# Projection low parts moved to VectorE among the convolution steps, and the merged sum turned block by block between branch and output products

## The chip, the cores and the metric

The kernel runs on one core of one Trainium2 chip. The metric is the device time of one execution in microseconds (us). A core has TensorE (PE, with its weight loads as PEld), VectorE (DVE), ScalarE (ACT), GpSimd (POOL) and the SyncE queue (SP), each with its own instruction stream. They are tied together by counting semaphores.

## What is computed

Two layers on a residual stream h of 256 tokens by 1024 channels. Cut to what matters here:

```python
proj = x @ w_in                      # aq, ak, av, dq, dk, dv, dz, dab, pu, gates
o_attn  = windowed_gqa(aq, ak, av, ...)
o_delta = delta_branch(dq, dk, dv, dz, a, b, ...)    # 5-tap conv + silu on dq, dk, dv, then chunked scans
o_pool  = pool_branch(pu, ...)
up = einsum('bsnc,ncd->bsnd', [o_attn, o_delta, o_pool], w_branch)
merged = sum_n(sigmoid(gates)[n] * up[n])
h = layer_norm(alpha * h + merged @ w_out)
h = layer_norm(alpha * h + ffn(h))   # layer 0: dense SwiGLU; layer 1: top-2 of 8 experts
```

## The kernel before

**Products in three matmuls.** Most products are made in fp32r: each operand is split into a high part (ACT copies it with rounding) and a low part (the rest, one subtraction), and PE adds high x high, high x low and low x high. A part of a weight is 128 x 1024 numbers: one ACT copy (`high(n)`, `mix_high(n)`) and one subtraction (`low(n)`, `mix_low(n)`).

**Projection stage (P1).** 25 parts in the order of `P1_PARTS`: dk 0 to 3, dq 4 to 7, dv 8 to 11, kvab 12, q 13 to 16, z 17 to 20, pu 21 to 24. I call PE's work on part n "tile n" (24 matmuls of 256 columns each up to part 16). Its high part lies in one of four buffers (`HI_BUFS`), so `high(n)` waits until tile n-4 is done. The subtractions are shared out: of parts 0 to 20, DVE takes the odd ones and 0 and 20 in layer 0 (`P1_LOW_V`), POOL the rest (`P1_LOW_P`, `low` at L805); in layer 1 POOL has parts 0 and 1 too, and issues them during the layer norm that ends layer 0. Between its subtractions DVE runs the convolution: six blocks of ten instructions (two TENSOR_SCALAR at L2031, eight SCALAR_TENSOR_TENSOR at L2028), one block behind each of `low(5)`, `low(7)`, ... `low(15)`. ACT takes tiles out of PSUM (`evac`, L1650) and applies silu to each block of convolution results. In layer 0, POOL's queue also has, behind its nine subtractions, four copies that build the attention bias table `strip` (L824). They wait for `rows_out` and read DRAM.

**Scan stage.** The delta scans are many 64 x 64 matmuls with waits between them. `fill(phase)` puts fp32 gate products (`ring,hT`, 128 x 512) into them, in numbers from `FILLS`, 96 in all; what is not placed follows in "rest".

**Branch and output stage.** Three branches (a = 0, 1, 2) give four output blocks each, j = 0 to 3 (token tile T = j % 2, column half hf = j // 2). DVE multiplies each by its gate (`merge(k)`, k = 4a + j), and POOL adds k = 4 to 11 into `merged` (L918, semaphore `mrg`). Then PE transposes `merged` into banks 0 to 3 (L1478, 16 transposes of 128 x 128), ACT and DVE split the results into `hTh` and `hTl`, and the output product follows in banks 4 to 7.

Of the kernel before, what the change touches and what calls it, by code (L numbers as in the profile page):

```python
# [14 lines left out]
F32 = mybir.dt.float32  # L15
# [64 lines left out]
FILLS += [(f"{what}{lev}_0", n) for lev in range(1, LEVELS) for what, n in (("y", 1), ("u", 2))]  # L80
FILLS += [("grow", 5), ("x0_2", 2), ("x0_3", 1)]
FILLS += [(f"{what}{lev}_1", n) for lev in range(1, LEVELS) for what, n in (("y", 1), ("u", 2))]
FILLS += [("sa2", 1), ("sb2", 2), ("sa3", 1)]
# [101 lines left out]
def build(nc, A, out):  # L185
    es = ExitStack()
    with es:
# [209 lines left out]

        def mix_low_at(l, n):

            return len(P1_LOW_V[l]) + 2 + n + 1 + (2 if n >= 4 else 0)  # L400

        OD_LOW = [len(v) + 2 + 4 + 2 for v in P1_LOW_V]

# [157 lines left out]
        pads = lsem("pads")  # L561
        p1_high, p1_low_v, p1_low_p, p1_used = (lsem(n) for n in ("p1_high", "p1_low_v", "p1_low_p", "p1_used"))
        conv_st = lsem("conv_st")
# [216 lines left out]
        def _(pool):  # L780
            g = nc.gpsimd
            for l in range(DEPTH):
# [18 lines left out]
                if l < 1:  # L801
                    params(0)
                def low(n):
                    pool.wait_ge(p1_high, n + 1)
                    g.tensor_tensor(p1_part(w_lo, n), p1_part(slot, n), p1_hi(n).bitcast(F32), ALU.subtract).then_inc(p1_low_p, 1)  # L805

                if l < 1:
# [4 lines left out]
                    pool.dma_start(A["rows"], bias_rows.rearrange("h (a n) -> h a n", a=1).to_broadcast([QH, COPIES, 512])).then_inc(rows_out, 16)  # L812
                for n in P1_LOW_P[l][:2 * l]:
                    low(n)
                pool.dma_start(poolw, A["pool_w"][l:l + 1].rearrange("a g c d -> c (a g) d")).then_inc(poolw_in, 16)
                for n in P1_LOW_P[l][2 * l:9 + 2 * l]:
                    low(n)
                if l < 1:
# [153 lines left out]
        def _(pe):  # L972
# [9 lines left out]
            for l in range(DEPTH):  # L982
# [31 lines left out]
                def p1_halves(n):  # L1014

                    loaded(ring, *P1_PARTS[n])
                    if n in P1_LOW_V[l]:
                        pe.wait_ge(p1_low_v, P1_LOW_V[l].index(n) + 1)
                    else:
                        pe.wait_ge(p1_low_p, P1_LOW_P[l].index(n) + 1)  # L1020
                    return p1_hi(n), p1_part(w_lo, n)
# [400 lines left out]
                def mix_weights(n):  # L1422

                    loaded(ring, MIX_PARTS[n][0])
                    pe.wait_ge(p1_low_v, mix_low_at(l, n))
                    return mix_hi(n), mix_part(w_lo, n)
# [6 lines left out]
                def branch_part(a, k, xh, xl):  # L1433

                    hi, lo = mix_weights(4 * a + k)
                    for j in range(4):
                        hf, T = j // 2, j % 2
                        if a == 1 and k == 0 and j == 0:
                            pe.wait_ge(gate_raw, 12)
                            pe.wait_ge(ot_ev, 2)  # L1440
                            pe.wait_ge(p1_low_v, OD_LOW[l])
# [7 lines left out]
                pe.wait_ge(o_done, 4)  # L1449
                pe.wait_ge(p1_low_v, len(P1_LOW_V[l]) + 1)  # L1450
                for k in range(2):
# [20 lines left out]

                pe.wait_ge(mrg, 8)
                for i in (0, 2, 1, 3):
                    T, kq = i // 2, i % 2
                    for j in range(4):
                        k = 4 * kq + j
                        last = t.transpose(ps[i][:, j * P:j * P + P], merged[:, T, k * P:k * P + P], ident)  # L1478
                    last.then_inc(mt_mm, 1)

                def out_part(hf, T, s, k2):
                    hi, lo = mix_weights(12 + 4 * hf + s)
                    k = 2 * s + k2
                    c, tok = slice(k2 * 512, k2 * 512 + 512), slice(T * P, T * P + P)
                    return three(ps[4 + 2 * hf + T][:, :], hTh[:, k, tok], hTl[:, k, tok], hi[:, c], lo[:, c], k == 0, k == KT - 1)

                for s in range(4):
                    if s % 2 == 0:
                        pe.wait_ge(mt_d, s + 2)
                    for T in range(NT):  # L1490
# [4 lines left out]
                    if s < 3:  # L1495
                        last.then_inc(p1_mm, 1)
                for T in range(NT):
                    for s in range(4):
# [149 lines left out]
        def _(act):  # L1648
# [5 lines left out]
            for l in range(DEPTH):  # L1654
# [64 lines left out]
                for u in range(21):  # L1719
# [3 lines left out]
                    elif 17 <= u:  # L1723
                        high(u)
                    if u >= 4 and u % 2 == 0 and (u - 4) // 2 < 6:
                        silu((u - 4) // 2)

# [206 lines left out]
                sigmoid(10, 2)  # L1934
                for n in range(7, 15):
                    mix_high(n)
                for i in (0, 2, 1, 3):
                    act.wait_ge(mt_mm, (1, 3, 2, 4)[i])
                    f(hTh[:, 4 * (i % 2):4 * (i % 2) + 4, (i // 2) * P:(i // 2) * P + P],
                      ps[i][:, :].rearrange("p (j q) -> p j q", j=4)).then_inc(mt_a, 1)  # L1940
                for n in range(15, 20):
                    mix_high(n)
# [78 lines left out]
        def _(dve):  # L2021
# [22 lines left out]
            for l in range(DEPTH):  # L2044
# [21 lines left out]
                turned_lo(xTl, xTh, 0)  # L2066
                for n in (0, 1, 3)[2 * l:]:
                    low(n)
# [5 lines left out]

                for j in range(6):
                    low(2 * j + 5)
                    dve.wait_ge(p1_ev, 2 * j + 2)
                    for tap in range(CONV):
                        for q in range(2):
                            t = 2 * j + q  # L2080
                            o = (kT, qT, vT)[t // 4][:, t % 4, :]
                            w = convw[:, CONV * t + tap:CONV * t + tap + 1]
                            src = convin[:, t, tap:tap + SEQ]
                            if tap == 0:
                                ts(o, src, w, None, ALU.mult).then_inc(conv_st, 1)
                            else:
                                dve.wait_ge(conv_st, 10 * j + 2 * tap + q - 1)
                                stt(o, src, w, o, ALU.mult, ALU.add).then_inc(conv_st, 1)
                low(17)
                low(19)  # L2090
                dve.wait_ge(consts_in, 16)
# [238 lines left out]
                for k in range(4, 8):  # L2330
                    merge(k)
                mix_low(12)
                for k in range(8, 12):
                    merge(k)
                mix_low(13)
                mix_low(14)
                for i in (0, 2, 1, 3):
# [3 lines left out]
                    tt(hTl[:, kq, c], ps[i][:, :].rearrange("p (j q) -> p j q", j=4), hTh[:, kq, c].bitcast(F32), ALU.subtract).then_inc(mt_d, 1)  # L2341
                for n in range(15, 20):
# [29 lines left out]
                for hf in range(2):  # L2372
                    for T in range(NT):
                        dve.wait_ge(out_mm, 2 * hf + T + 1)
                        residual(T, hf, 4 + 2 * hf + T, res1)
                        dve.wait_ge(res1, 2 * hf + T + 1)
# [216 lines left out]
```

## Time and profile before

| | us |
|---|---|
| median of 3 runs | 1921.31 (1918.61 to 1924.26) |
| the profiled execution, its own time | 1918.87 |
| its span | 1917.3 |
| PE busy in it | 1807.3 (94%) |
| DVE busy | 1398.8 (73%) |
| ACT busy | 1163.3 (61%) |
| POOL busy | 243.8 (13%) |

The profile page gives the busy time of each engine, the span in 40 slices, and a chain of waits that ended last. PE holds 87% of that chain. Layer 0's mixing lasts to about 362 us, its dense part to about 555 us, layer 1's mixing to about 912 us, and the experts fill the rest. In the traces a row is: start, duration, engine, line, operation, output <- inputs, shape, count, and in brackets the idle time before it with what ended it.

### The profile page before, as it was taken

Reading aid. Unit: us, or ns where it says so; the run is one execution under the profiler, and the core shown is the slowest. Engines: PE = TensorE matmul, PEld = TensorE weight load, DVE = VectorE, ACT = ScalarE, POOL = GpSimd, SP = SyncE. Lnnn points to the kernel's source line nnn. Section 1 sums busy time; section 2 is a strip of 40 time slices with the busy share of each in tenths; the row PEclk is TensorE's granted clock in tenths of the full one; section 3 lists DMA queues with packets and bytes.
Section 4 is the critical chain, followed back from the end, with each engine's and each line's share of the span. In section 5 each row is a group of like instructions: output and inputs, shape, how many; then the busy total and the mean of one; then the engine's idle time right before and its main releaser. Section 6 shows DMA issues by size and latency. Waiting matters only on the chain.

```text
span 1917.3 us, 35742 instructions
## 1 busy us (share of the span) xinstructions
PE 1807.3 (94%) x14160; PEld 1461.2 (76%) x14160; DVE 1398.8 (73%) x1598; ACT 1163.3 (61%) x1428; POOL 243.8 (13%) x207
## 2 busy tenths in 40 slices
PE   7999899899969999899899999999999999999993
PEld 6866557799969766567688888888888888888882
DVE  5744436655568534346799999999999899998996
ACT  4562216344434742242678888888888888888873
POOL 3304322300024113303100000000000000000001
PEclk9999999999989999999899999999999999999997
DMA  7531126865243312058699999999999999999972
GB/s 268 170 144 47 47 90 266 312 270 217 90 162 147 140 45 74 20 198 333 250 380 361 396 372 376 382 364 391 376 377 380 367 393 375 378 378 363 392 298 77
DMA packets 43912, 501.67 MB, mean 262 GB/s; under 512 B 5224, under 2 KB 5768, under 8 KB 15264
## 3 DMA queue, kind: packets, MB, share of 16 engines
q1 hardware_dynamic: 34512, 467.94, 63.1%
q0 software_dynamic: 9296, 32.20, 4.8%
q8 instruction: 83, 1.36, 0.3%
q14 instruction: 21, 0.17, 0.0%
HBM read 479.67 MB, written 20.45 MB: 261 GB/s over the span
## 4 chain that ended last, share of the span: by engine, by line
PE 87%; DVE 6%; issue 2%; ACT 2%; DMA 2%; POOL 0%; SPq 0%; ACTq 0%; DVEq 0%; POOLq 0%
PE ps L976 85%; DVE M L2028 2%; PE ps L1606 1%; DMA ring<-in_w_in 1%; DVE h L2028 1%; DVE lo_ring L2025 1%; DVE M L2031 1%; ACT M L1650 1%; ACT w_hi L1650 0%; PE ps L1638 0%; DVE lnst L2350 0%; PE ps L1173 0%; PE ps L1478 0%; DMA strip<-yrows,row_of 0%; DVE M L2025 0%
## 5 line engine op out<-in xcount | busy, mean ns | idle before, releaser
L2025 DVE TENSOR_TENSOR lo_ring<-ring,w_hi 128x1024 fp32r<-128x1024 f32 x388 | 462.2, 1223 | 42.0 <-ACT w_hi L1650 22.5
L1650 ACT ACTIVATE w_hi<-ring 128x1024 fp32r<-128x1024 f32 x388 | 402.4, 1058 | 71.9 <-PE ps L976 65.1
L2025 DVE TENSOR_TENSOR lo_extra<-M,w_hi 128x1024 fp32r<-128x1024 f32 x288 | 344.9, 1223 | 23.2 <-ACT w_hi L1650 6.1
L976 PE MATMUL ps<-w_hi,xgh 128*128 128x512 f32 x896 | 355.2, 396 | 4.3 <-DVE lo_ring L2025 2.2
L976 PE MATMUL ps<-w_hi,xgl 128*128 128x512 f32 x896 | 349.7, 390 | 0.0
L1650 ACT ACTIVATE w_hi<-M 128x1024 fp32r<-128x1024 f32 x288 | 300.7, 1059 | 50.3 <-PE ps L976 50.3
L1650 ACT ACTIVATE M<-ps 128x512 f32<-128x512 f32 (+3 forms) x254 | 135.6, 544 | 268.9 <-PE ps L976 253.0
L976 PE MATMUL ps<-lo_ring,xgh 128*128 128x512 f32 x576 | 224.3, 389 | 0.0
L976 PEld LDWEIGHTS ps<-w_hi,xgh 128*128 128x128 f32 x896 | 168.2, 188 | 42.4 <-DVE lo_ring L2025 7.2
L976 PE MATMUL ps<-ring,hT 128*128 128x512 f32 (+2 forms) x512 | 198.8, 531 | 0.3 <-issue 0.3
L976 PEld LDWEIGHTS ps<-w_hi,xgl 128*128 128x128 f32 x896 | 168.2, 188 | 36.0
L976 PEld LDWEIGHTS ps<-M 64*64 64x64 f32 (+3 forms) x4370 | 96.4, 138 | 61.6 <-issue 52.1
L2025 DVE TENSOR_TENSOR M<-M,ps 128x512 f32<-128x512 f32 (+1 forms) x140 | 82.1, 603 | 82.8 <-PE ps L976 50.2
L976 PE MATMUL ps<-w_hi,ath 128*128 128x512 f32 x448 | 139.4, 392 | 0.0
L976 PE MATMUL ps<-w_hi,atl 128*128 128x512 f32 x448 | 138.1, 390 | 0.0
L976 PEld LDWEIGHTS ps<-ring,hT 128*128 128x128 f32 x512 | 83.1, 191 | 68.9 <-issue 64.7
L976 PE MATMUL ps<-M 64*64 64x64 f32 (+3 forms) x4370 | 113.7, 230 | 16.6 <-issue 8.3
L976 PE MATMUL ps<-lo_extra,xgh 128*128 128x512 f32 x320 | 124.6, 389 | 0.0
L976 PEld LDWEIGHTS ps<-lo_ring,xgh 128*128 128x128 f32 x576 | 108.2, 188 | 21.4
L947 POOL DMA_DIRECT2D yrows<-M x8 | 4.3, 537 | 939.4 <-ACT M L1650 939.4
L976 PE MATMUL ps<-hTh,dw_hi 128*128 128x256 f32 x352 | 100.4, 285 | 3.0 <-DVE lo_extra L2025 3.0
L976 PE MATMUL ps<-hTl,dw_hi 128*128 128x256 f32 x352 | 100.4, 285 | 0.0
(228 smaller groups left out, 3138.3 us busy)
## 6 DMA issues: line engine op xcount, KB each, us to landing
ring<-in_moe_wg SPq DMA_DIRECT2D x41, 2048.0 KB, 9.0
ring<-in_moe_wu SPq DMA_DIRECT2D x32, 2048.0 KB, 9.4
M<-in_moe_wd SPq DMA_DIRECT2D x32, 2048.0 KB, 9.2
M<-in_moe_wu SPq DMA_DIRECT2D x24, 2048.0 KB, 9.8
ring<-in_moe_wd SPq DMA_DIRECT2D x24, 2048.0 KB, 9.7
ring<-in_w_in SPq DMA_DIRECT2D x22, 2048.0 KB, 7.6
M<-in_moe_wg SPq DMA_DIRECT2D x16, 2048.0 KB, 9.4
ring<-in_ffn_w SPq DMA_DIRECT2D x9, 2048.0 KB, 9.3
```

The source lines that it names most:

```text
L947: pool.dma_start(A["yrows"][bass.ds(p * CAP, CAP), :], y[0:CAP, :]).then_inc(y_out, 16)
L976: return t.matmul(o, a, b, start=start, stop=stop, skip_group_check=shared)
L1606: last = t.transpose(ps[6][:, j * CAP:j * CAP + CAP], ae[0:CAP, b % 2, j * P:j * P + P], ident[0:CAP, 0:CAP])
L1650: return nc.scalar.activation(o, i, func, **kw)
L2025: return v.tensor_tensor(o, a, b, op)
L2028: return v.scalar_tensor_tensor(out=o, in0=a, scalar=s, in1=b, op0=op0, op1=op1)
L2031: return v.tensor_scalar(o, a, s1, s2, op0, op1) if op1 is not None else v.tensor_scalar(o, a, s1, None, op0)
```

## The change

1. All low parts of the projection are made by DVE, in both layers. The order on DVE becomes `low(0..3)`, the four copies to `hT`, then for n = 4 to 19 `low(n)`, and behind each odd n up to eight convolution instructions (60 in all). ACT's silu moves to the units 5, 8, 11, 14, 17, 20.
2. POOL has no subtraction in P1 any more. In layer 0 its four `strip` copies then stand right behind the copies before them.
3. One fill more in `grow` and one more in `y1_1`, two fewer in "rest"; `scan_state(1)` stands behind the fills of `u2_1` instead of ahead of them.
4. The transposes of `merged` go to banks 4 to 7, in four groups of four: block 0 behind branch product j = 2, blocks 2 and 1 behind j = 3, block 3 between the first output products. The output product goes to banks 0 to 3, and its first half is cut in two by token tile. ACT's and DVE's steps follow that order, with `mix_low(13)` ahead of `merge(8)`.

```diff
-        P1_LOW_V = [[0] + [n for n in range(len(P1_PARTS)) if n % 2 or n >= 20]]
-        P1_LOW_V.append(P1_LOW_V[0][2:])
-        P1_LOW_P = [[n for n in range(len(P1_PARTS)) if n not in v] for v in P1_LOW_V]
+        P1_LOWS = len(P1_PARTS)
...
-FILLS += [("grow", 5), ("x0_2", 2), ("x0_3", 1)]
+FILLS += [("grow", 6), ("x0_2", 2), ("x0_3", 1)]
...
                     if lev == 2:
+                        fill(f"u{lev}_1")
                         scan_state(1)
+                        continue
...
-                for n in P1_LOW_P[l][2 * l:9 + 2 * l]:
-                    low(n)
...
+                for n in range(4, 20):
+                    low(n)
+                    if n % 2:
+                        for i in range(8 * (n // 2 - 2), min(60, 8 * (n // 2 - 1))):
+                            conv(i)
...
+                def turn_merged(i):
+                    T, kq = i // 2, i % 2
+                    pe.wait_ge(up_ev, 4 + i + 1)
+                    pe.wait_ge(mrg, 4 + 2 * kq + T + 1)
+                    for j in range(4):
+                        k = 4 * kq + j
+                        last = t.transpose(ps[4 + i][:, j * P:j * P + P], merged[:, T, k * P:k * P + P], ident)
+                    last.then_inc(mt_mm, 1)
...
+                    if j == 2:
+                        turn_merged(0)
+                turn_merged(2)
+                turn_merged(1)
...
+                for T in range(NT):
+                    pe.wait_ge(mt_d, T + 1)
+                    pe.wait_ge(up_ev, 8 + T + 1)
+                    for s in range(2):
+                        for k2 in range(2):
+                            last = out_part(0, T, s, k2)
+                    if T == 0:
+                        turn_merged(3)
...
+                mix_low(12)
+                mix_low(13)
+                for k in range(8, 11):
+                    merge(k)
+                merged_low(0)
+                merge(11)
+                merged_low(2)
+                merged_low(1)
+                mix_low(14)
+                merged_low(3)
```

DVE in P1 of layer 0, before (`lo_ring<-ring,p_hi` is a subtraction, `M<-M,convw` the convolution):

```order
L2070 COPY hT<-ps 128x4x128 x4
L2025 TENSOR_TENSOR lo_ring<-ring,p_hi_64 128x1024
L2031 TENSOR_SCALAR M<-M,convw 128x256 x2
L2028 SCALAR_TENSOR_TENSOR M<-M,convw 128x256 x8
L2025 TENSOR_TENSOR lo_ring<-ring,p_hi_66 128x1024
L2031 TENSOR_SCALAR M<-M,convw 128x256 x2
L2028 SCALAR_TENSOR_TENSOR M<-M,convw 128x256 x8
```

The same place now:

```order
L2083 COPY hT<-ps 128x4x128 x4
L2038 TENSOR_TENSOR lo_ring<-ring,p_hi_63 128x1024
L2038 TENSOR_TENSOR lo_ring<-ring,p_hi_64 128x1024
L2044 TENSOR_SCALAR M<-M,convw 128x256 x2
L2041 SCALAR_TENSOR_TENSOR M<-M,convw 128x256 x6
L2038 TENSOR_TENSOR lo_ring<-ring,p_hi_65 128x1024
L2038 TENSOR_TENSOR lo_ring<-ring,p_hi_66 128x1024
L2041 SCALAR_TENSOR_TENSOR M<-M,convw 128x256 x2
L2044 TENSOR_SCALAR M<-M,convw 128x256 x2
L2041 SCALAR_TENSOR_TENSOR M<-M,convw 128x256 x4
```

Two subtractions stand together, and eight convolution instructions follow instead of ten.

POOL at the start of layer 0, before (one row stands for each of the nine subtractions; two are shown):

```order
L812 DMA rows<-M 256x1x512
L815 DMA M<-in_pool_w 128x4x128
L805 ISA
L805 TENSOR_TENSOR lo_ring<-ring,p_hi_65 128x1024
L805 TENSOR_TENSOR lo_ring<-ring,p_hi_63 128x1024
```

Now:

```order
L804 DMA router<-in_router_w 128x8x8
L806 DMA rows<-M 256x1x512
L807 DMA M<-in_pool_w 128x4x128
L814 DMA strip<-rows 32x8x384 x4
L821 ISA
```

The `strip` copies have moved ahead to the first place behind the weights of the pool branch.

PE where the branch products end, before, with what each row waits for (`oDl` is the low part of the delta branch, `hTh` and `hTl` after L1478 the two parts of `merged`):

```order
L976 MATMUL ps<-mix_hi_68,oDl 128x512
L1478 MATMUL ps<-cst,M 128x128 x16
L976 MATMUL ps<-xTl,hTh 128x512
L976 MATMUL ps<-lo_ring,hTh 128x512
L976 MATMUL ps<-xTl,hTl 128x512
```

And now, from the end of branch product j = 3 (the first group of four stands twelve matmuls ahead of it, behind j = 2):

```order
L966 MATMUL ps<-mix_hi_68,oDl 128x512
L1458 MATMUL ps<-cst,M 128x128 x8
L966 MATMUL ps<-xTl,hTh 128x512
L966 MATMUL ps<-lo_ring,hTh 128x512
...
L966 MATMUL ps<-mix_hi_69,hTl 128x512
L1458 MATMUL ps<-cst,M 128x128 x4
```

The sixteen transposes in a row have become 4, 8 and 4, with branch or output products between.

## Rows read from the trace of the kernel before

**Rows 1.** Chain of waits, layer 0, P1: start, us, what.

```profile
48.11 2.68 DVE M L2031 x2
50.79 5.30 DVE M L2028 x8
57.37 2.84 PE ps L976 x17
```

**Rows 2.** Timeline of DVE, layer 0, P1.

```profile
57.15 0.60 DVE L2031 TENSOR_SCALAR M<-M,convw 128x256 f32<-128x256 f32 x2
57.67 3.24 DVE L2028 SCALAR_TENSOR_TENSOR M<-M,convw 128x256 f32<-128x256 f32 x8
60.84 1.21 DVE L2025 TENSOR_TENSOR lo_ring<-ring,p_hi 128x1024 fp32r<-128x1024 f32 x1
```

**Rows 3.** Timeline of POOL, layer 0, P1.

```profile
50.85 2.58 POOL L805 TENSOR_TENSOR lo_ring<-ring,p_hi 128x1024 fp32r<-128x1024 f32 x1 [0.48 <-ACT p_hi L1650]
...
82.93 2.35 POOL L824 DMA_DIRECT2D strip<-rows  x4
```

**Rows 4.** Timeline of ACT, layer 0: high part 4, evacuations, gate product.

```profile
29.55 1.06 ACT L1650 ACTIVATE p_hi<-ring 128x1024 fp32r<-128x1024 f32 x1 [3.57 <-DMA ring<-in_w_in]
...
34.67 0.39 ACT L1650 ACTIVATE M<-ps 128x256 f32<-128x256 f32 x1 [1.49 <-PE ps L976]
...
37.50 0.39 ACT L1650 ACTIVATE M<-ps 128x256 f32<-128x256 f32 x1 [1.50 <-PE ps L976]
...
279.70 0.60 ACT L1650 ACTIVATE ring<-ps 128x512 f32<-128x512 f32 x1 [6.27 <-PE ps L976]
```

**Rows 5.** DMA view: the z load issued at 84.84, then two earlier loads.

```profile
ring<-in_w_in SPq DMA_DIRECT2D x1, 2048.0 KB, 13.6
...
ring<-in_w_in SPq DMA_DIRECT2D x2, 2048.0 KB, 7.8
```

**Rows 6.** DMA view, 90 to 92 us: queue, packets, MB, share of the engines.

```profile
q1 hardware_dynamic: 31, 0.51, 86.2%
q0 software_dynamic: 30, 0.13, 19.1%
```

**Rows 7.** Timeline of PE: matmuls with the idle time before them.

```profile
27.22 0.35 PE L976 MATMUL ps<-xTh,p_hi 128*128 128x256 f32 x1 [3.01 <-POOL lo_ring L805]
...
209.08 0.33 PE L976 MATMUL ps<-cst,M 64*64 64x64 f32 x4 [0.54 <-issue]
...
219.29 0.30 PE L976 MATMUL ps<-M 64*64 64x64 f32 x5 [1.17 <-DVE M L2186]
...
231.80 0.21 PE L976 MATMUL ps<-M 64*64 64x64 f32 x1 [1.96 <-issue]
...
330.74 0.33 PE L1478 MATMUL ps<-cst,M 128*128 128x128 f32 x1 [3.03 <-POOL M L918]
...
606.81 0.36 PE L976 MATMUL ps<-xTh,p_hi 128*128 128x256 f32 x1 [0.49 <-DVE lo_ring L2025]
```

**Rows 8.** Stretches: us, PE, PEld, DVE, ACT, POOL busy, PEclk, DMA share, GB/s.

```profile
28.00:31.00 3.00, 3.00 (x17) 3.00 (x16) 2.55 (x5) 1.45 (x3) 0.31 (x1) 0.50 0.98 406
...
332.00:334.00 2.00, 2.00 (x9) 1.53 (x8) 1.89 (x3) 1.65 (x5) 0.00 (x0) 0.50 0.98 418
```

**Rows 9.** Chain of waits, end of layer 0's last layer norm.

```profile
560.25 1.20 DVE h L2028
...
561.56 4.59 DVE h L2028 x2
...
566.23 3.20 DVE h L2028
```

**Rows 10.** Timeline of DVE, branch products of layer 0.

```profile
320.80 1.59 DVE L2025 TENSOR_TENSOR lo_ring<-ring,xTl 128x1024 fp32r<-128x1024 f32 x1
...
327.74 0.69 DVE L2025 TENSOR_TENSOR M<-ps,M 128x512 f32<-128x512 f32 x1 [2.08 <-PE ps L976]
```

**Rows 11.** Timeline of POOL, the adds into the merged sum, layer 0.

```profile
317.52 9.78 POOL L918 TENSOR_TENSOR M<-M 128x512 f32<-128x512 f32 x7 [15.42 <-DVE M L2025]
```

More of the change, by code:

```diff
@@ L80 @@
 FILLS += [(f"{what}{lev}_0", n) for lev in range(1, LEVELS) for what, n in (("y", 1), ("u", 2))]
-FILLS += [("grow", 5), ("x0_2", 2), ("x0_3", 1)]
-FILLS += [(f"{what}{lev}_1", n) for lev in range(1, LEVELS) for what, n in (("y", 1), ("u", 2))]
+FILLS += [("grow", 6), ("x0_2", 2), ("x0_3", 1)]
+FILLS += [(f"{what}{lev}_1", n + (lev == 1 and what == "y")) for lev in range(1, LEVELS) for what, n in (("y", 1), ("u", 2))]
 FILLS += [("sa2", 1), ("sb2", 2), ("sa3", 1)]
@@ L396, in mix_hi, with mix_low_at @@
             return mix_bufs[MIX_HI[n]]
-        def mix_low_at(l, n):
-            return len(P1_LOW_V[l]) + 2 + n + 1 + (2 if n >= 4 else 0)
-        OD_LOW = [len(v) + 2 + 4 + 2 for v in P1_LOW_V]
+        def mix_low_at(n):
+            return P1_LOWS + 2 + n + 1 + (2 if n >= 4 else 0)
+        OD_LOW = P1_LOWS + 2 + 4 + 2
         def w_lo(s):
@@ L561, in build @@
         pads = lsem("pads")
-        p1_high, p1_low_v, p1_low_p, p1_used = (lsem(n) for n in ("p1_high", "p1_low_v", "p1_low_p", "p1_used"))
+        p1_high, p1_low_v, p1_used = (lsem(n) for n in ("p1_high", "p1_low_v", "p1_used"))
         conv_st = lsem("conv_st")
@@ L1016, in p1_halves @@
                     loaded(ring, *P1_PARTS[n])
[L1017 to L1020, printed above, removed]
+                    pe.wait_ge(p1_low_v, n + 1)
                     return p1_hi(n), p1_part(w_lo, n)
@@ L1424, in mix_weights @@
                     loaded(ring, MIX_PARTS[n][0])
-                    pe.wait_ge(p1_low_v, mix_low_at(l, n))
+                    pe.wait_ge(p1_low_v, mix_low_at(n))
                     return mix_hi(n), mix_part(w_lo, n)
@@ L1449, in _ @@
                 pe.wait_ge(o_done, 4)
-                pe.wait_ge(p1_low_v, len(P1_LOW_V[l]) + 1)
+                pe.wait_ge(p1_low_v, P1_LOWS + 1)
                 for k in range(2):
@@ L1471, in _ @@
                     last.then_inc(up_mm, 1)
[L1473 to L1479, printed above, removed]
+                    if j == 2:
+                        turn_merged(0)
+                turn_merged(2)
+                turn_merged(1)
                 def out_part(hf, T, s, k2):
@@ L1484, in out_part @@
                     c, tok = slice(k2 * 512, k2 * 512 + 512), slice(T * P, T * P + P)
[L1485 to L1489, printed above, removed]
+                    return three(ps[2 * hf + T][:, :], hTh[:, k, tok], hTl[:, k, tok], hi[:, c], lo[:, c], k == 0, k == KT - 1)
+                for T in range(NT):
[4 more added lines that the diff above has]
+                            last = out_part(0, T, s, k2)
+                        if T:
+                            last.then_inc(p1_mm, 1)
+                    if T == 0:
+                        turn_merged(3)
+                pe.wait_ge(mt_d, 4)
+                for s in range(2, 4):
                     for T in range(NT):
@@ L1496, in _ @@
                         last.then_inc(p1_mm, 1)
+                pe.wait_ge(up_ev, 12)
                 for T in range(NT):
@@ L1724, in _ @@
                         high(u)
-                    if u >= 4 and u % 2 == 0 and (u - 4) // 2 < 6:
-                        silu((u - 4) // 2)
+                    if u >= 5 and u % 3 == 2:
+                        silu((u - 5) // 3)
                 act.wait_ge(consts_in, 16)
@@ L1934, in _, with merged_high @@
                 sigmoid(10, 2)
-                for n in range(7, 15):
-                    mix_high(n)
-                for i in (0, 2, 1, 3):
+                def merged_high(i):
                     act.wait_ge(mt_mm, (1, 3, 2, 4)[i])
                     f(hTh[:, 4 * (i % 2):4 * (i % 2) + 4, (i // 2) * P:(i // 2) * P + P],
-                      ps[i][:, :].rearrange("p (j q) -> p j q", j=4)).then_inc(mt_a, 1)
-                for n in range(15, 20):
+                      ps[4 + i][:, :].rearrange("p (j q) -> p j q", j=4)).then_inc(mt_a, 1)
+                for n in range(7, 14):
+                    mix_high(n)
+                merged_high(0)
+                mix_high(14)
+                merged_high(2)
+                merged_high(1)
+                mix_high(15)
+                merged_high(3)
+                for n in range(16, 20):
                     mix_high(n)
@@ L2066, in _ @@
                 turned_lo(xTl, xTh, 0)
-                for n in (0, 1, 3)[2 * l:]:
+                for n in range(4):
                     low(n)
@@ L2073, in _, with conv @@
                 dve.wait_ge(pads, 2)
[L2075 to L2090, printed above, removed]
+                def conv(i):
+                    j, tap, q = i // 10, i % 10 // 2, i % 2
+                    t = 2 * j + q
+                    o = (kT, qT, vT)[t // 4][:, t % 4, :]
+                    w = convw[:, CONV * t + tap:CONV * t + tap + 1]
+                    src = convin[:, t, tap:tap + SEQ]
+                    if tap == 0:
+                        dve.wait_ge(p1_ev, 2 * j + 2)
+                        ts(o, src, w, None, ALU.mult).then_inc(conv_st, 1)
+                    else:
+                        dve.wait_ge(conv_st, 10 * j + 2 * tap + q - 1)
+                        stt(o, src, w, o, ALU.mult, ALU.add).then_inc(conv_st, 1)
+                for n in range(4, 20):
[3 more added lines that the diff above has]
+                            conv(i)
                 dve.wait_ge(consts_in, 16)
@@ L2331, in _, with merged_low @@
                     merge(k)
[L2332 to L2337, printed above, removed]
+                def merged_low(i):
                     dve.wait_ge(mt_a, (1, 3, 2, 4)[i])
```

11 lines of the change are left out of this document (3 added, 8 removed).

## The prediction

> **What bounds the kernel now.** I read four things in this order: the chain of waits, the pauses of TensorE, the engine that ends each pause, and the granted clock behind it. PE carries the chain nearly everywhere, so an edit is worth what it takes from PE's pauses, from the stretches in which PE works at its lower clock, or from the places where the chain leaves PE. The change touches five such places; the dense part and the experts it leaves alone.
>
> In P1 of layer 0 the chain runs over DVE until 57.37, where PE starts tile 11 [rows 1]. The reader should compare two convolution blocks of the same ten instructions: 2.68 + 5.30 = 8.0 us in the chain [rows 1] against 3.7 us a few microseconds later (57.15 to 60.84) [rows 2]. The slow one lies beside a POOL subtraction of 2.58 us [rows 3], and so, wholly or in half, do two others in layer 0 and four in layer 1. The surplus of 4.3 us in a slow block splits into 2.1 on the two TENSOR_SCALAR and 2.1 on the eight others, each about the length of one POOL instruction: the two engines do not share, they wait for each other. At the end of layer 0 the same shows in the layer norm: a pass over h costs 1.20 us, but the three that lie beside POOL's `low(0)` and `low(1)` of layer 1 cost 4.59 + 3.20 [rows 9].
>
> **Part 1a, layer 0, P1 (gain).** Alone, a subtraction costs 1.13 us on DVE (1.21 less the 0.08 by which rows overlap) and ten convolution instructions 3.69, so 0.37 each [rows 2]. A pair of subtractions with eight of them is 2.26 + 2.95 = 5.2 us. PE needs 37.50 - 34.67 = 2.83 us per tile [rows 4], 5.66 for the two tiles that the pair feeds. So DVE, now with all the subtractions, is just the faster of the two, and the chain should go back to PE. The start is set by the load of dq: its high part can only begin at 29.55, behind a DMA wait [rows 4], and ends at 30.6. Here the moved `strip` copies (4 x 384 KB) count. Before, they were issued at 82.93 [rows 3]; now POOL reaches them at about 22 us (their wait is for a copy issued at 6.5 that lands 15 us later), in the middle of the first weight loads. No row shows them there. Bounds: beside them a 2 MB load took 13.6 us, otherwise 7.8 [rows 5]; dq had some 5.5 us to go, so up to 5.5 x 13.6/7.8 - 5.5 = 4.1 us of delay, and nothing if they go behind. The nearer row is that of two busy queues: as many packets each, 31 and 30, but 19% of the engines' time for the small ones [rows 6]; 5.5 x 0.19/0.81 = 1.3 us. I take 1.3: high(4) ends at 31.9, low(4) at 33.1, tile 4 starts there, and tiles follow at 2.83 us, since DVE gets ahead at 0.45 us per pair. Tile 11 starts at 33.1 + 7 x 2.83 = 52.9 instead of 57.37: 4.5 us. The pause ahead of tile 2, 3.01 us on POOL [rows 7], shrinks to 1.7 but that is inside this sum, since dq's load ends later. PE's clock was at its lower level from 28.0 to 31.4 (0.50 in [rows 8]) and again for as long after 57.4; one such stretch costs 1.7 us. The second loses its pause. The pause before tile 4, 1.5 us, may bring one of its own; I book 0.5 of the 1.7. **Layer 0 P1: -5.0, bounds -1.5 (load 4.1 late and the clock down) to -7.5.**
>
> **Part 1b, start of layer 1 (gain).** The three passes over h fall from 7.79 to 3.6 us [rows 9]: 4.2 less. Against it, `low(0)` was ready before the turned h and now stands behind it on DVE: +1.2. Then two pauses of PE, 0.49 [rows 7] and 0.45, go with the slow blocks. From tile 4 on DVE waits only for high parts, one behind each tile. **-4.2 + 1.2 - 0.9 = -3.9, bounds -2.5 to -4.8.**
>
> **Part 2, the fills (gain).** A gate product costs (6.27 + 0.60)/8 = 0.86 us [rows 4]. The one in `y1_1` goes into a pause of 1.17 on DVE in either layer [rows 7]: 0.86 each. The one in `grow` meets a pause of 0.54 in layer 0 [rows 7] and 0.13 in layer 1. What is placed is missing from "rest": together **-2.4**. Moving `scan_state(1)` behind two fills may fill a pause of 1.96 with no releaser [rows 7]; such pauses stand at nearly equal counts of small matmuls, so I expect it to come back one group later and book 0, bounds -1.7 and +1.7.
>
> **Part 3, the merged sum (gain, twice).** Before, PE stood 3.03 us until POOL's last add was done [rows 7], and then worked at half clock (0.50 in [rows 8]) for 3.4 us, a loss of 1.7. Now only the first group of transposes has little cover. Branch product j = 2 ends at 324.95 (one j is 2.08 + 0.69 = 2.77 us, the last ended at 327.7) [rows 10]. Add k = 8 must be done. DVE reaches merge(8) later than before, as `mix_low(13)` now stands ahead of it: `mix_low(12)` took 1.59 us beside the adds [rows 10], so merge(8) starts near 323.9, and its add takes 1.24 to 1.40 (seven in 9.78) [rows 11]: 325.8. PE waits 0.85. Blocks 2 and 1 have their adds by 328.4, when j = 3 still runs (to 329.1); the last add ends by 332 at the latest, while PE is in the first output products (to 333); `merged_low(0)` and `mix_low(13)` are long done. So one pause of 0.85 for one of 3.03: -2.2, and I expect the clock to stay up behind so short a pause: -1.7. **-3.9 per layer, -7.8 together, bounds -1 and -4.6 per layer.** DVE and ACT have the same work and wait for PE in the output product as before.
>
> The Trainium skill speaks to this place (SBUF — State Buffer, "SBUF: two separate sides"): VectorE with two SBUF operands and GpSimd take an exclusive lock for a whole instruction. The row for `mix_low(12)` is dearer by 0.38 us only, not by a whole add; by the rule at its full price merge(8) would be some 0.8 us later, and the sum smaller by 1.6.
>
> **The sum.** -5.0 - 3.9 - 2.4 + 0 - 7.8 = -19.1 us. Against the profiled execution's own 1918.87 that is 1899.8; it lies 2.4 below the median of the runs shown, 1921.31, so as a median 1902.2.
>
> **Rivals.**
>
> *B, the strip copies take the first loads' time.* For: rows 5, and all loads stand on full queues there. Against: rows 6. Price: dq 4.1 late, and the clock falls behind a pause of 4 us: gain of layer 0 P1 1.5 instead of 5.0, total -15.6, 1905.7. The Trainium skill has a rule for it (DMA: Bandwidth & Descriptors, "Queues, rings and completion order"): an engine goes from queue to queue packet by packet, whatever their size. The trace agrees, 31 to 30.
>
> *C, the merged sum stays late.* Each of the four groups waits for an add, and adds are stretched by DVE's work (2.2 us for the last). If the pauses add up to 2 us and the clock falls anyway, 1.0 instead of 3.9 per layer remains: -13.3, 1908.0. For: the adds are a serial row on the slowest engine. Against: only the first lies close.
>
> *D, more.* The load is not delayed, the clock stays up in P1, and the pause at `scan_state(1)` goes: -19.1 - 2.5 - 1.7 - 1.7 = -25, 1896.3.
>
> *E, slower: DVE becomes the bound of P1.* If the slow blocks were not POOL's doing, the pair would cost 2.26 + 2.68 + 6 x 0.66 = 8.9 us for 5.66 us of PE's work. Four pairs lie ahead of tile 12; with 8.9 each, tile 12 would end at 71.6 instead of 64.7 in layer 0 and 4.8 late in layer 1, and with the other 10.2 gained the result is +1.5, 1922.8; it turns at a pair of 8.7 us. Against: the fast block [rows 2], with the same code.
>
> **Chances.** A (the sum) 0.60, B 0.15, C 0.13, D 0.08, E 0.04. The range takes in A with its bounds, B, most of C and D: 1894 to 1910. A measurement of this kernel can tell 0.3%, 5.8 us, from no change. Faster by more than that: all of A, B, C and D but what lies above 1915.5, 0.92; within 0.3%: 0.06; slower by more: 0.02, the far end of E.
>
> **What would show it.** In the profile after: no POOL subtraction in P1, the convolution instructions all at 0.37; PE without pause from tile 4 to tile 12, tile 11 starting near 53 us; the high part 4 starting near 30.9 instead of 29.55 (B: 33.6); the last passes of the layer norm at 1.2 each, layer 1's tile 0 near 3 us sooner after them; a pause of about 1 us at the first group of L1458 and granted clock 1.00 behind it (C: 0.50). The prediction is wrong if PE waits for `lo_ring` between tiles 5 and 16, if the load of dq comes later than 34, or if the scan's pauses grow.

## The result, and the profile after

| | us |
|---|---|
| before, median of 4 runs (1916.19 to 1924.26) | 1919.96 |
| after, median of 4 runs (1896.40 to 1902.71) | 1898.15 |
| ratio, 95% interval | 0.9898 [0.9881, 0.9915] |
| profiled execution after: its own time, its span | 1897.02, 1895.4 |
| the same kernel measured again in a later session, ratio | 1902.00, 0.9929 [0.9913, 0.9946] |

The forecast was 1902.2, between 1894 and 1910, so the total came out as written. The ratio is not the plain quotient of the two medians, which is 0.9886. The steps did not all come out as written. By the means over all kernels tried, given below, the fills gave almost twice their upper bound, and two terms lie a few tenths of a us under their lower bound, which is less than those stages vary. That the total hit is in part luck: errors of opposite sign cancelled.

Part 4 of the page after, the chain by engine, with the busy times of part 1:

```profile
PE 1798.4 (95%) x14160; PEld 1456.3 (77%) x14160; DVE 1389.7 (73%) x1618; ACT 1163.5 (61%) x1428; POOL 181.6 (10%) x187
...
PE 90%; DVE 3%; issue 2%; ACT 2%; DMA 1%; POOL 1%; SPq 0%; ACTq 0%; DVEq 0%; POOLq 0%
```

POOL lost its 20 subtractions (243.8 to 181.6 us). VectorE took them over and is still busy for less time than before, 1389.7 in place of 1398.8.

**P1 of layer 0**, which answers to [rows 1 to 4] and [rows 7]. Timeline of POOL of the kernel after:

```profile
21.60 2.34 POOL L814 DMA_DIRECT2D strip<-rows  x4 [13.65 <-DMA rows<-M]
```

Timeline of PE of the kernel after, first rows of tiles 2 and 4:

```profile
25.33 0.36 PE L966 MATMUL ps<-xTh,p_hi 128*128 128x256 f32 x1 [2.00 <-DVE lo_ring L2038]
...
34.56 0.36 PE L966 MATMUL ps<-xTh,p_hi 128*128 128x256 f32 x1 [1.79 <-ACT M L1656]
```

Timeline of ACT: evacuation of unit 0, high part 4, evacuation of unit 2:

```profile
25.10 0.37 ACT L1656 ACTIVATE M<-ps 128x256 f32<-128x256 f32 x1
32.00 1.06 ACT L1656 ACTIVATE p_hi<-ring 128x1024 fp32r<-128x1024 f32 x1 [6.53 <-DMA ring<-in_w_in]
...
34.17 0.38 ACT L1656 ACTIVATE M<-ps 128x256 f32<-128x256 f32 x1
```

Timeline of DVE: low parts 4 and 5, then the first eight instructions of the convolution:

```profile
33.19 2.36 DVE L2038 TENSOR_TENSOR lo_ring<-ring,p_hi 128x1024 fp32r<-128x1024 f32 x2 [4.34 <-ACT p_hi L1656]
35.47 0.61 DVE L2044 TENSOR_SCALAR M<-M,convw 128x256 f32<-128x256 f32 x2
35.99 2.45 DVE L2041 SCALAR_TENSOR_TENSOR M<-M,convw 128x256 f32<-128x256 f32 x6
```

High part 4 starts at 32.00. Tile 4 starts at 34.56. The row names ACT as its releaser, but PE waits there only for `low(4)` and for the first evacuation, and that one was done at 25.47. `low(4)` is the first of the two DVE rows from 33.19 and ends near 34.4. The evacuation of unit 2 happens to end at 34.55, so the label follows the latest event and names the wrong engine. From there PE has no pause until 132.68, and the convolution runs at (0.61 + 2.45)/8 = 0.38 us per instruction: the slow blocks of [rows 1] are gone. Yet tile 4 starts no sooner than before: 34.56 against 34.47. Tile 11 starts at 54.77 instead of 57.37, 2.6 us sooner where 4.5 were forecast.

**Start of layer 1**, chain of waits of the kernel after, for [rows 9]:

```profile
552.69 2.49 DVE h L2041 x2
...
555.26 1.29 DVE h L2041
...
559.24 0.69 DVE xTl L2038
559.93 1.14 DVE lo_ring L2038
```

The three passes take 3.8 in place of 7.8 us, and `low(0)` now stands at the end of the chain, as priced.

**The scan**, timeline of PE after, for [rows 7]: the waits at the product in `y1_1` and the pauses behind it.

```profile
216.33 0.80 PE L966 MATMUL ps<-M 64*64 64x64 f32 x36 [0.32 <-DVE M L2201]
...
222.96 0.73 PE L966 MATMUL ps<-cst,M 64*64 64x64 f32 x33 [1.43 <-issue]
232.17 0.45 PE L966 MATMUL ps<-cst,M 64*64 64x64 f32 x11 [1.87 <-issue]
```

**The merged sum**, chain of waits after, for [rows 10, 11]:

```profile
318.42 1.27 POOL M L908
...
319.83 0.63 PE ps L1458 x4
320.46 2.77 PE ps L966 x12
323.23 0.87 PE ps L1458 x8
324.11 2.79 PE ps L966 x12
326.89 0.44 PE ps L1458 x4
```

DVE's timeline ahead of it: `mix_low(12)`, `mix_low(13)`, merge(8) and merge(9):

```profile
313.91 1.59 DVE L2038 TENSOR_TENSOR lo_ring<-ring,xTl 128x1024 fp32r<-128x1024 f32 x1
315.43 2.31 DVE L2038 TENSOR_TENSOR lo_ring<-ring,mix_hi 128x1024 fp32r<-128x1024 f32 x1
317.67 1.28 DVE L2038 TENSOR_TENSOR M<-ps,ring 128x512 f32<-128x512 f32 x2
```

One pause is left, 1.81 us (318.02 to 319.83) ahead of the first group, in place of 3.03. No other group of transposes waits. `mix_low(13)` starts at 315.43, while POOL is still in an add that ends at 316.66; from there to its end are 1.1 us, the length of a subtraction alone. Three stretches of the kernel after; the columns are those of [rows 8]:

```profile
26.00:30.00 4.00, 4.00 (x23) 4.00 (x22) 2.85 (x5) 0.00 (x0) 0.00 (x0) 0.57 1.00 284
...
67.00:71.00 4.00, 4.00 (x22) 4.00 (x22) 0.81 (x1) 0.38 (x2) 0.00 (x0) 0.57 0.39 125
...
322.00:326.00 4.00, 4.00 (x23) 3.38 (x22) 2.35 (x4) 2.35 (x4) 1.48 (x2) 1.00 0.98 422
```

A stretch that reads 0.57 over four microseconds is about 3.4 us at PE's lower clock (half of full speed) and costs 1.7 us. Behind the merged sum it is gone.

### The profile page after: what moved, and what is told of

It reads as the page before. It is cut to its first block, busy times and chain, and to the rows that moved or that the text cites. A ratio compares the mean times of both kernels' runs of the same rounds, so it can differ in the third digit from the quotient of the medians.

```text
span 1895.4 us, 35754 instructions
## 1 busy us (share of the span) xinstructions
PE 1798.4 (95%) x14160; PEld 1456.3 (77%) x14160; DVE 1389.7 (73%) x1618; ACT 1163.5 (61%) x1428; POOL 181.6 (10%) x187
## 4 chain that ended last, share of the span: by engine, by line
PE 90%; DVE 3%; issue 2%; ACT 2%; DMA 1%; POOL 1%; SPq 0%; ACTq 0%; DVEq 0%; POOLq 0%
PE ps L966 87%; PE ps L1612 1%; DMA ring<-in_w_in 1%; DVE h L2041 1%; POOL M L908 1%; ACT M L1656 1%; DVE lo_ring L2038 1%; DVE lo_extra L2038 0%; ACT w_hi L1656 0%; PE ps L1644 0%; DVE lnst L2371 0%; DVE M L2041 0%; PE ps L1160 0%; DMA strip<-yrows,row_of 0%; ACT L1656 0%
## 5 line engine op out<-in xcount | busy, mean ns | idle before, releaser
L2038 DVE TENSOR_TENSOR lo_ring<-ring,w_hi 128x1024 fp32r<-128x1024 f32 x388 | 462.2, 1223 | 42.0 <-ACT w_hi L1656 22.5
L966 PEld LDWEIGHTS ps<-w_hi,atl 128*128 128x128 f32 x448 | 84.1, 188 | 17.6
```

What stands on the lines that cost most here:

```text
L966: return t.matmul(o, a, b, start=start, stop=stop, skip_group_check=shared)
L2038: return v.tensor_tensor(o, a, b, op)
```

## Experiments

**How to read them.** Medians of one kernel differ by up to 4 us between sessions (1898.15 and 1902.00), and the terms in dispute are of that size. So I cut each profiled execution into stages by the same events and compare stage by stage: P1 from PE's first tile to POOL's first product with the norm weights; the scan from there to the end of branch product j = 2; the merged sum from there to the fourth residual row on VectorE; the start of layer 1 from the first turn of h to tile 0. In the kernel after these events stand at 15.87, 100.67, 318.02 and 346.76 in layer 0, and 554.12 and 561.21 at the start of layer 1. Stages in us, layer 0 and layer 1:

| kernel | ratio to before | P1 | scan | merged | start of 1 |
|---|---|---|---|---|---|
| before | 1 | 88.1, 78.2 | 220.9, 223.5 | 31.7, 31.7 | 9.9 |
| fills only | 0.9975 | 87.0, 78.6 | 218.3, 217.9 | 31.6, 31.6 | 9.9 |
| merged only | 0.9989 | 84.6, 77.7 | 218.8, 223.3 | 28.7, 28.7 | 9.9 |
| lows only | 0.9968 | 84.5, 79.2 | 219.9, 222.3 | 31.6, 31.9 | 7.1 |
| after, merged as before | 0.9951 | 84.9, 80.5 | 216.3, 220.0 | 30.9, 30.9 | 7.1 |
| after, fills as before | 0.9954 | 86.1, 79.1 | 220.1, 223.6 | 28.7, 28.7 | 7.1 |
| after, scan_state(1) as before | 0.9926 | 86.4, 78.5 | 217.1, 219.2 | 28.7, 28.7 | 7.1 |
| after | 0.9898 | 84.8, 78.1 | 217.4, 216.7 | 28.7, 28.7 | 7.1 |
| after, again | 0.9929 | 86.4, 78.5 | 216.4, 217.6 | 28.7, 28.7 | 7.0 |
| after, one low on POOL | 0.9926 | 84.7, 79.2 | 217.0, 219.3 | 28.7, 28.7 | 7.1 |
| after, strips late | 0.9890 | 81.1, 79.0 | 217.1, 217.1 | 28.7, 28.7 | 7.1 |
| after, low 13 behind | 0.9903 | 85.9, 77.7 | 217.4, 218.0 | 26.9, 26.9 | 7.1 |
| after, both mends | 0.9882 | 81.3, 78.5 | 217.3, 217.4 | 26.9, 26.9 | 7.1 |
| after, both mends, two more fills | 0.9855 | 81.1, 78.1 | 214.3, 215.8 | 26.9, 26.9 | 7.1 |

The merged sum and the start of layer 1 repeat to 0.1 us wherever their own code and neighbours are the same; P1 and the scan of one code vary by up to 3.5 us. In part this follows the lower-clock stretches, which fall elsewhere in each execution. Eight kernels have the new P1 with early strip copies. The three with one such stretch between tile 4 and the end of P1 in layer 0 take 84.5 to 84.8 us; four of the five with two, or one of double length, take 85.9 to 86.4, the fifth 84.9.

### The parts alone

The low parts alone (with the convolution's order, the spread SiLU and the early strip copies):

```
before.py, with only:
- P1_LOW_V, P1_LOW_P; low(n) on POOL
+ all low(n) on DVE, between them conv(i); silu spread over u
```

> The kernel before with only the first part of the change: all low parts of P1 on VectorE, interleaved with the convolution, SiLU spread, strip copies early. Theory: worth 5.0 + 3.9 = 8.9 us as forecast; the two traces give 4.1 by 132 us and 3.5 between the dense part's end and layer 1's P1, so 7.6 to 8.9 faster than before, about 1911. Rival (the gains need the other parts, as the clock's lower stretches fall elsewhere): 3 us or less.

1910.96 us, 0.9968 [0.9958, 0.9978]: by the ratio 6.1 us less, under the 7.6 to 8.9 expected. P1 of layer 0 shows the reason in the table: 84.5, where the two other kernels with the old P1 have 84.6 and 87.0. The 88.1 of the kernel before, against which I reckoned, was the longest of the three. No run tells the subtractions from the spread SiLU that came with them.

```
before.py, with only:
- ("grow", 5)   + ("grow", 6);   y1_1: 1 product + 1
- scan_state(1) ahead of fill("u2_1")   + behind it
```

> The kernel before with only the fills moved (one more product in grow and y1_1, scan_state(1) behind u2_1). Forecast: 2.4 us less than before. If the places of the fills themselves are worth the 12 us by which the changed kernel with the old fills is slower: 9 to 12 us less. If parts do not add because short pauses and lower-clock stretches fall anew with every shift: anything between 0 and 6 us less, with its own pattern of pauses that nothing releases.

1912.95 us, 0.9975 [0.9963, 0.9987]: 4.8 us less, twice the forecast of 2.4.

```
before.py, with only:
- pe.wait_ge(mrg, 8), then four groups of transposes
+ turn_merged(0) behind j = 2, (2) and (1) behind j = 3, (3) in the output product
```

> The kernel before with only the merged sum turned block by block. Forecast 7.8 us less than before; by the traces' pauses (3.03 to 1.8) and one lower-clock stretch of 1.7 per layer 5.8 us. Rival (the 11 us by which the changed kernel with the old merged part is slower are its own): 9 us or more.

1914.97 us, 0.9989 [0.9976, 1.0001]: 2.1 us less by this, which alone would not be told from nothing. Its stage is 3.0 us shorter in each layer all the same. The profiled execution took 1908.74, the shortest of its runs, which reach to 1920.32: the stage's saving is under the spread of the rest. The three ratios add to 0.9932, beside 0.9929 for the whole in the same session as the last two: within their intervals the parts add up. The first measurement of the whole, 0.9898, lies further off.

### The parts taken out of the changed kernel

```
after.py, with the wait for all eight adds and the transposes as in before.py
```

> The changed kernel with the merged sum turned as before (one wait for all eight adds). Theory: forecast 3.9 per layer, 7.8 us slower than the changed kernel; by the traces 2.9 to 3.0 per layer, 5.9 us (pause 3.03 in place of 1.8, and the lower clock of 1.7 behind it): 1904 to 1906. Rival (only the pauses differ, the clock's stretch moves elsewhere): 2 x 1.2 = 2.4 us.

1908.27, 0.9951 [0.9934, 0.9967]. The nearest neighbour of the same session is the changed kernel with one subtraction on POOL (0.9926, below): 4.8 us slower than that, where 5.9 were expected. Timeline of PE in it:

```profile
323.26 1.97 PE L1467 MATMUL ps<-cst,M 128*128 128x128 f32 x16 [3.04 <-POOL M L908]
325.92 0.50 PE L966 MATMUL ps<-xTl,hTh 128*128 128x512 f32 x1 [0.70 <-DVE hTl L2014]
```

Here the clock stayed up behind the pause of 3.04, and yet the stage is only 0.7 to 0.8 shorter than before: PE now comes to the output product early and waits 0.70 for VectorE's low part of the turned sum. So the 1.7 of lower clock before hid a wait of 0.7. Turned block by block, that wait has its cover too. With the clock up in both, the change is worth 30.9 - 28.7 = 2.2 per layer, not 3.0.

```
after.py, with FILLS and scan_state(1) as in before.py
```

> The changed kernel with the fills and scan_state(1) where they were. The scan's two stretches are 2.8 and 6.1 us shorter in the changed kernel, where 2.4 were forecast in all. If the fills' places do it: 8.9 us slower than the changed kernel, 1907. Rival (the fills give 2.4; the rest are lower-clock stretches and pauses with no releaser that fall differently after any shift of the program): 2 to 4 us slower, and the trace has its own pattern of stretches.

1909.21, 0.9954 [0.9937, 0.9971]: by ratios 5.4 us slower than the same neighbour (0.9926), 4.8 slower than the changed kernel of the later session and 10.7 slower than that of the first; 8.9 were expected. The stages say it better: 220.1 and 223.6, near those of the other kernels with the old fills, and together 8.5 more than the means of the kernels with the new fills (217.1 and 218.1). A stretch of layer 1's scan in this kernel:

```profile
766.00:770.00 4.00, 4.00 (x51) 1.88 (x47) 1.29 (x2) 0.00 (x0) 0.00 (x0) 0.63 0.02 4
```

At the same place in the kernel with the low parts only:

```profile
766.00:770.00 4.00, 4.00 (x46) 1.98 (x36) 1.29 (x2) 0.00 (x0) 0.00 (x0) 0.57 0.02 4
```

And in the kernel after, where this place comes some 7 us sooner:

```profile
756.00:760.00 4.00, 3.02 (x69) 1.73 (x68) 1.74 (x4) 0.00 (x0) 2.85 (x3) 1.00 0.01 4
760.00:764.00 4.00, 4.00 (x133) 2.43 (x131) 1.74 (x3) 1.20 (x2) 1.80 (x2) 1.00 0.02 4
```

All four kernels with the old fills have a lower-clock stretch right behind this place in layer 1, none of the ten with the new fills has one.

```
after.py:
- fill("u2_1"); scan_state(1)
+ scan_state(1); fill("u2_1")
```

> The changed kernel with only scan_state(1) put back ahead of the two products of u2_1; the counts of the fills stay changed. Forecast: 0, between 1.7 faster and 1.7 slower. Rival: the move is what the fills' surplus came from, then 5 to 10 us slower, with a pause or a lower-clock stretch at that place in both layers.

1902.17, 0.9926 [0.9909, 0.9944], beside 0.9929 for the changed kernel: no difference beyond the noise of about 3 us. The rival, 5 to 10 us slower, is out: the counts of the fills do most or all of it.

> The changed kernel unaltered, on the chip of the three runs beside it, as their common yardstick. Expected: 1.0 to 1.1% less than before, 19 to 22 us; the same stages gain in its trace, but the 4 us stretches of lower clock behind short pauses may stand elsewhere.

1902.00, 0.9929 [0.9913, 0.9946]: at 13.6 us less it is under the 19 to 22 expected. P1 of layer 0 takes 86.4 in place of 84.8, with a lower-clock stretch behind tile 4 (36 to 40 us) that the first profiled execution does not have there. The two spans differ by 2.9 us, the stages by 1.9 in all; the rest lies outside them.

### Two engines, one at a time

```
after.py: low(8) on POOL, on a semaphore of its own; DVE's loop leaves it out
```

> The changed kernel with one subtraction per layer, low(8), back on POOL beside the convolution on VectorE. Theory (the two engines wait for each other for a whole instruction): a convolution block beside it takes about 2.1 us more, the POOL row 2.5 us or more; since VectorE loses 2.1 and is spared 1.13, the total stays within 1.5 us of the changed kernel. Rival (the slow blocks of before had another cause): that block stays at 0.37 us per instruction and POOL's row near 2.3.

1902.40, 0.9926 [0.9909, 0.9944]. Timeline of POOL in it:

```profile
43.07 3.10 POOL L817 TENSOR_TENSOR lo_ring<-ring,p_hi 128x1024 fp32r<-128x1024 f32 x1 [18.99 <-ACT p_hi L1661]
```

Timeline of DVE in it, low part 9:

```profile
44.24 3.02 DVE L2043 TENSOR_TENSOR lo_ring<-ring,p_hi 128x1024 fp32r<-128x1024 f32 x1 [0.32 <-ACT p_hi L1661]
```

A subtraction on DVE that overlaps POOL's takes 3.02 in place of 1.22 us. It ends at 47.26, and POOL's at 46.17: 1.1 us, about a whole subtraction, after POOL was done. In layer 1 POOL's row (579.65, 2.71 us) meets the convolution instead. Four of its instructions in this kernel, then the same four in the kernel after:

```profile
579.23 3.81 DVE L2046 SCALAR_TENSOR_TENSOR M<-M,convw 128x256 f32<-128x256 f32 x4
578.73 1.67 DVE L2041 SCALAR_TENSOR_TENSOR M<-M,convw 128x256 f32<-128x256 f32 x4
```

They take 2.1 us more, the surplus that was expected and that each half of a slow block had before. By the page, DVE is busy 1391.3 us with two subtractions fewer, 1389.7 with them: 1.6 + 2 x 1.22 = 4.0 us, so handing one over costs VectorE 2.0 us to spare it 1.2. The cause of the slow blocks is shown by one instruction put back, not only by the removal of 20. The total does not move by more than the noise, 0.9926 beside 0.9929, and no pause of PE comes back in P1.

### The two places that fell short

```
after.py, POOL, ahead of the strip copies:
+ pool.wait_ge(p1_ev, 20)
```

> The changed kernel, with the four strip copies held back until P1's unit 20 has left PSUM. Theory (they delay the first weight loads): high(4) starts near 29.6 instead of 32.0, the pauses of ScalarE on loads at 41.5 and 56.0 shrink, PE starts tile 4 about 2.4 us sooner, total 2 to 3 us less than the changed kernel. Rival (the load of dq is late for another reason, or the gain is lost again at the gates): total the same within 0.5 us, or high(4) still at 32.

1895.26, 0.9890 [0.9873, 0.9907]. Timeline of ACT in it:

```profile
29.15 1.06 ACT L1657 ACTIVATE p_hi<-ring 128x1024 fp32r<-128x1024 f32 x1 [3.58 <-DMA ring<-in_w_in]
```

High part 4 is back at 29.15. PE has no pause between tile 2, at 25.45, and 128.71; tile 11 starts at 52.49. P1 takes 81.1 us, where the eight kernels with early copies and the new P1 take 84.5 to 86.4 (mean 85.5): 4.4 us, more than the 2 to 3 expected. By the ratios the total is 7.5 us under the changed kernel on the same chip (0.9929) and 1.5 under its first measurement (0.9898). The DMA view of the kernel after, 24 to 32 us (queue, packets, MB, share of the engines):

```profile
q1 hardware_dynamic: 156, 2.06, 83.3%
q0 software_dynamic: 122, 0.44, 18.6%
```

The same view with the copies held back, 24 to 29 us:

```profile
q1 hardware_dynamic: 161, 2.11, 99.2%
```

The same 2.1 MB of weights took 8 us in place of 5. q0's share is the 19% that I had reckoned with; but a weight packet took 0.83 x 8 x 16/156 = 0.68 us beside the copies and 0.99 x 5 x 16/161 = 0.49 us alone. The share of time would make 5 x (1 + 0.19/0.81) = 6.2 us of the 5, the count of packets 5 x (1 + 122/156) = 8.9.

```
after.py, DVE:
  mix_low(12)
- mix_low(13)
  merge(8), merge(9), merge(10)
+ mix_low(13)
```

> The changed kernel with mix_low(13) moved behind merge(8), merge(9), merge(10). Theory (mix_low(13), 2.31 us beside a POOL add, holds merge(8) back): PE's pause at the first group of transposes falls from 1.81 to 0 to 0.3 us in each layer, total 3 to 3.6 us less. Rival (the last adds become late in turn, or output products wait for mix_low(13)): the pause moves to the second or third group or to output product 13, total the same within 1 us.

1897.14, 0.9903 [0.9888, 0.9918]. Timeline of DVE in it:

```profile
316.55 0.68 DVE L2038 TENSOR_TENSOR M<-ps,ring 128x512 f32<-128x512 f32 x1
...
319.79 1.57 DVE L2038 TENSOR_TENSOR lo_ring<-ring,mix_hi 128x1024 fp32r<-128x1024 f32 x1
```

PE's pause is gone in both layers, and the stage is 26.9 in place of 28.7 us, 1.8 twice, to the tenth what was expected; nothing waits for `mix_low(13)`, and it costs 1.57 where it was 2.31. By the ratio it gained 5 us on the changed kernel on the same chip (0.9929) and nothing on that of the first session (0.9898): its total alone shows nothing, its stage does.

> Both edits together: strip copies late and mix_low(13) behind three merges. Theory: the gains add, 5 to 6.5 us less than the changed kernel, near 1892. Rival: less than the larger of the two, since lower-clock stretches fall differently.

1893.82, 0.9882 [0.9866, 0.9898], under both measurements of the changed kernel; all its runs (1890.11 to 1895.46) are shorter than any of the changed kernel's. P1 81.3 and merged 26.9: both mends hold together. Their stages give 4.2 + 3.6 = 7.8 us, more than the 5 to 6.5 expected; the totals give 9.0 and 3.1 us by the two measurements.

### More fills

```
after.py with both mends:
+ one more product in u1_1 and one in u2_1, taken from "rest"
```

> The changed kernel with both mends (strip copies late, mix_low(13) behind three merges) and one more gate product in each of u1_1 and u2_1, taken from the rest. In layers 0 and 1 the scan (from P1's end to product j = 2) took 217.3 and 217.4 us with the mends alone, with pauses without releaser of 5.0 and 5.4 us. Theory (a product placed among small matmuls also covers such a pause near it): these pauses fall by 0.9 to 1.7 us per layer and the scan with them, total 1.8 to 3.4 us less than with the mends alone, ratio 0.987. Rival (the pauses only move): scan within 0.5 us of 217.4 in both layers, ratio 0.988.

1889.88, 0.9855 [0.9829, 0.9882]. Timeline of PE in layer 0, with both mends alone:

```profile
220.10 0.73 PE L967 MATMUL ps<-cst,M 64*64 64x64 f32 x33 [1.43 <-issue]
228.52 0.45 PE L967 MATMUL ps<-cst,M 64*64 64x64 f32 x11 [1.25 <-issue]
```

The same places with two more products:

```profile
218.16 0.79 PE L967 MATMUL ps<-cst,M 64*64 64x64 f32 x35 [0.55 <-issue]
226.60 0.46 PE L967 MATMUL ps<-cst,M 64*64 64x64 f32 x15 [0.43 <-issue]
```

Each of the two pauses gives back 0.8 to 0.9, a whole product (0.86 by [rows 4]). The scan of layer 0 is 3.0 shorter: 1.7 by these two, and most of the rest goes with a lower-clock stretch (143 to 147 with both mends alone) that is missing here. In layer 1 the same pauses were short already and their sum did not fall (5.4 and 5.5); its scan is 1.6 shorter, about one lower-clock stretch (678 to 683 in the kernel with both mends, none there here). So the theory holds in the one pair of traces in layer 0 and not in layer 1. This is the fastest version tried.

## Why the prediction was right in sum, and where its steps were not

What each term came to, by the means of the stages of all kernels that share its code:

| term | forecast, bounds | profiled pair | means over kernels |
|---|---|---|---|
| P1 of layer 0 | -5.0, -1.5 to -7.5 | -3.3 | 86.6 to 85.5: -1.1 |
| start and P1 of layer 1 | -3.9, -2.5 to -4.8 | -2.9 | -2.8 + 0.6 = -2.2 |
| fills | -2.4, -4.1 to -0.7 | -3.6 - 6.8 = -10.4 | -2.8 - 5.0 = -7.8 |
| merged sum | -7.8, -2 to -9.2 | -6.0 | -6.0 |
| sum | -19.1 | -22.5, and +0.6 outside the stages | -17.1 |

The ratios of the two measurements give -19.6 and -13.6, the medians -21.8 and -14.2. By the means, three of the four terms lie outside their bounds. For the first two this is by 0.4 and 0.3 us only, and P1 of layer 0 rests on three kernels with the old P1, which take 84.6 to 88.1; so only the fills are outside for certain. The total lies so near the forecast because the fills' surplus paid for what P1 and the merged sum lacked: with the fills as booked the means give -11.7, 1909.6 as a median, at the edge of the range. That closeness was luck and not foresight.

**P1 of layer 0: the failed step.** The half about VectorE was right: blocks at 0.38, no slow ones, and with the copies held back the stage is 86.6 - 81.2 = 5.4 us shorter. The step that failed is "5.5 x 0.19/0.81 = 1.3 us" for the early strip copies. High part 4 came 2.85 us later than without them (32.00 against 29.15). Counted from the start of tile 0 the delay is 2.6 us, in the second measurement too. I took q0's share of the engines' time as what the loads lose; it is what the copies' own packets take, and the weight packets beside them grew from 0.49 to 0.68 us as well. The delay lies between my 1.3 and the 4.1 of rival B. The rest of B's case, a pause ahead of tile 4 with a lower-clock stretch behind it, stood in five of the eight kernels with early copies, though not in the first profiled execution; the mean gain of 1.1 is near its 1.5. A price from packet counts (8.9 us for the 8 measured) would have been nearer than mine from shares (6.2). The Trainium skill (DMA: Bandwidth & Descriptors, "Queues, rings and completion order") says that a DMA engine takes turns between its queues by whole packets. The 122 packets of the copies beside 156 of the weights agree with it.

**Start of layer 1: right at the layer norm, missed in P1.** -4.2 + 1.2 forecast -3.0; the stage gives -2.8 in every kernel. The -0.9 of two pauses in P1 did not come. The pauses are gone, but two of the three kernels with the old P1 do not have them either, so they were no fixed cost of it. And 8 of the 11 kernels with the new P1 have a lower-clock stretch between 600 and 616 us by the granted clock, and one of the three with the old has one at 616. The profiled execution after was one of those without.

**Fills: right in place, far too small.** The wait for VectorE in `y1_1` fell from 1.17 to 0.32 in both layers, by 0.85, a product's 0.86. The sum missed two things. The product also covers pauses without a releaser near it (those of 0.3 us and more in the scan add up to 7.1 before and 5.6 after in layer 0, 6.9 and 5.7 in layer 1); [rows 7] show one of 1.96 a few microseconds behind, which I thought would come back one group later. And in layer 1 a lower-clock stretch of 1.7 always followed that place and is gone. Why the product keeps it away is not shown. `scan_state(1)` was booked at 0, and no difference can be told from 0.

**Merged sum: the mechanism right, one size off.** The pause is 1.81 and not 0.85, because `mix_low(13)` took 2.31 us beside a POOL add and held merge(8) back. The Trainium skill's rule (SBUF — State Buffer, "SBUF: two separate sides"), a lock for the whole instruction, stood in the prediction with its price: merge(8) 0.8 later, the sum smaller by 1.6. The add behind merge(8) was 0.8 us later than forecast, and the two stages gave 6.0, 1.8 less than 7.8. Here that price fits, 1.6 beside the measured 1.8, and my row for `mix_low(12)`, dearer by 0.38 only, was the wrong neighbour. The clock stayed up in both layers, as forecast, and in every other kernel turned block by block; of the four turned in one go it fell in three. Rival C fell.

**Rivals D and E.** E fell by the first view: the pair of subtractions with eight convolution instructions takes 5.3 us and PE never waited for VectorE between tiles 5 and 16. D's three conditions did not hold in any one kernel. B's low gain for P1 of layer 0 came true by the means (1.1), not in the profiled pair (3.3); that the total did not follow it to 1905.7 is owed to the fills, which gave 5 us more than booked.

## What to carry to other kernels

A DMA that moves earlier because the instructions ahead of it on its queue are gone belongs in the sum as a price for the loads it meets, and here the count of packets priced it better than the share of time. Four small copies took back 4.3 of a gain of 5.4 us, and one wait on POOL returned it. A subtraction handed to GpSimd beside a busy VectorE saved it 1.2 us and cost it 2.0, so "free" engines are to be priced on both. Where several terms of a few microseconds add up, compare stages over all kernels that share their code: one pair of traces gave P1 3.3 us where the mean gives 1.1.

## What the runs showed that I had not expected

- The same kernel measured in two sessions gained 19.6 and 13.6 us by its ratios. Its stages with stalls by dependency repeat to 0.1 us (28.7 and 28.7; 7.1 and 7.0), while those with short pauses of PE among small matmuls differ by 1 to 3. The stretches at half clock fall at 16 to 20, 26 to 30, 67 to 71 and 145 to 150 us in one execution, at 36 to 40 and 70 to 74 in the other.
- A stretch at half clock need not follow a pause of PE. The one at 67 to 71 stands 32 us behind the last pause, at 34.56.
- A pause of 3.04 us did not bring the clock down in the changed kernel with the old merged sum, where the same pause did so in the kernel before. What the clock costs can also hide a wait: 1.7 of lower clock there hid 0.7 of waiting.
- Pauses of PE without a releaser are not fixed in number. One large product (0.86 us) placed a few microseconds ahead of one shortened it by 0.8 to 0.9, in layer 0. That PE's instructions arrive during the large product is my reading, and only argued.
- The releaser that a row names can be an event that merely ends at the same moment (ACT at 34.55 for a wait on DVE's `low(4)`).
